# First block of a two-block decoder kernel: head transposes, rotations and index heads placed among the last three projection chunks; gate and index columns placed ahead of the values

**Trace summary.** One profiled execution on the slowest core, in us unless ns is written; L12 is line 12 of the kernel. 1 busy time (PEld: TensorE's weight loads), 2 busy tenths in 40 slices (PEclk: granted clock), 3 DMA queues, 4 the chain that ended last, 5 costly groups with the idle time before them and its releaser, 6 DMA issues.

```text
span 2018.7 us, 31221 instructions
## 1 busy us (share of the span) xinstructions
PE 1897.9 (94%) x12538; PEld 1732.6 (86%) x12538; DVE 1364.3 (68%) x2154; ACT 944.7 (47%) x1405; POOL 96.8 (5%) x104
## 2 busy tenths in 40 slices
PE   6899999898899989998998999998999899989997
PEld 5788999787799989997988889997999788879997
DVE  4476778637678876676676677777666677755445
ACT  5566444546654464444654244444444455424442
POOL 0000000000000000000003101100000001300100
PEclk9999999999999999998999799998999899979999
DMA  6215777421477767774430257775775332035552
GB/s 255 81 64 188 271 279 278 175 106 64 143 270 275 286 224 279 291 270 148 152 120 1 85 205 284 292 268 201 291 265 195 132 127 82 1 125 175 183 207 82
DMA packets 54509, 374.42 MB, mean 185 GB/s; under 512 B 6016, under 2 KB 6656, under 8 KB 12800
## 3 DMA queue, kind: packets, MB, share of 16 engines
q1 hardware_dynamic: 51536, 361.98, 48.8%
q0 software_dynamic: 2304, 9.93, 1.3%
q10 hardware_dynamic: 560, 0.99, 0.2%
HBM read 371.83 MB, written 1.05 MB: 185 GB/s over the span
## 4 chain that ended last, share of the span: by engine, by line
PE 82%; DVE 9%; ACT 6%; issue 2%; DMA 0%; ACTq 0%; SPq 0%; DVEq 0%
PE bank L686 15%; PE bank L687 14%; PE bank L688 14%; PE bank L807 5%; PE bank L808 5%; PE bank L809 5%; PE bank L741 4%; PE bank L743 4%; PE bank L742 4%; DVE w_lo L1780 2%; PE bank L1230 1%; PE bank L1240 1%; ACT w_hi L1313 1%; PE bank L946 1%; DVE scratch L2266 1%
## 5 line engine op out<-in xcount | busy, mean ns | idle before, releaser
L686 PE MATMUL bank<-hT_hi,w_hi 128*128 128x256 f32 x2432 | 702.0, 289 | 12.1 <-DVE hT_lo L2213 9.4
L687 PE MATMUL bank<-hT_lo,w_hi 128*128 128x256 f32 x2432 | 696.0, 286 | 0.0
L688 PE MATMUL bank<-hT_hi,w_lo 128*128 128x256 f32 x2432 | 695.6, 286 | 0.0
L1780 DVE TENSOR_TENSOR w_lo<-raw,w_hi 128x2048 fp32r<-128x2048 f32 (+4 forms) x270 | 604.4, 2243 | 98.6 <-ACT w_hi L1313 98.5
L1313 ACT ACTIVATE w_hi<-raw 128x2048 fp32r<-128x2048 f32 (+4 forms) x270 | 505.5, 1875 | 167.4 <-PE bank L809 118.4
L686 PEld LDWEIGHTS bank<-hT_hi,w_hi 128*128 128x128 f32 x2432 | 472.4, 194 | 24.8 <-issue 16.7
L687 PEld LDWEIGHTS bank<-hT_lo,w_hi 128*128 128x128 f32 x2432 | 473.2, 195 | 2.8 <-issue 0.5
L688 PEld LDWEIGHTS bank<-hT_hi,w_lo 128*128 128x128 f32 x2432 | 473.0, 194 | 0.2
L807 PE MATMUL bank<-w_hi,hid_hi 128*128 128x512 f32 x528 | 206.7, 391 | 2.1 <-DVE hid_lo L1846 2.1
L808 PE MATMUL bank<-w_lo,hid_hi 128*128 128x512 f32 x528 | 206.2, 391 | 0.0
L809 PE MATMUL bank<-w_hi,hid_lo 128*128 128x512 f32 x528 | 205.4, 389 | 0.0
(11 more groups left out here) (380 smaller groups left out, 2119.3 us busy)
## 6 DMA issues: line engine op xcount, KB each, us to landing
raw<-in_wb SPq DMA_DIRECT2D x158, 1024.0 KB, 4.8
raw<-in_wa SPq DMA_DIRECT2D x94, 1024.0 KB, 4.9
scratch<-in_wm SPq DMA_DIRECT2D x72, 1024.0 KB, 7.0
raw<-in_wb SPq DMA_DIRECT2D x8, 940.0 KB, 4.6
raw<-in_wb SPq DMA_DIRECT2D x4, 936.0 KB, 4.6
lnw<-in_ln_g POOLq DMA_DIRECT2D x6, 512.0 KB, 4.3
lnw<-in_ln_b POOLq DMA_DIRECT2D x6, 512.0 KB, 5.3
scratch<-in_c SPq DMA_DIRECT2D x5, 512.0 KB, 3.6
```

The lines of the kernel that those rows point to most:

```text
L686: nc.tensor.matmul(out, ah, bh, start=(i == 0), stop=False)
L687: nc.tensor.matmul(out, ah, bl, start=False, stop=False)
L688: last = nc.tensor.matmul(out, al, bh, start=False, stop=(i == n - 1))
L1780: nc.vector.tensor_tensor(w_lo[:, slot, 0:width], raw[:, raw_slot, 0:width], w_hi[:, slot, 0:width].bitcast(F32), ALU.subtract).then_inc(l ...
```

**Starting point.**

- time, median of 3 (lowest to highest): 2012.86 us (2006.04 to 2013.57)
- profiled execution: its own time / its span: 2020.51 us / 2018.7 us
- mean granted TensorE clock: 0.965 of full
- TensorE busy (share of the span): 1897.9 us (94%)
- VectorE busy: 1364.3 us (68%)
- ScalarE busy: 944.7 us (47%)
- first layer's stretch from 70.5 us to 101 us: TensorE busy: 9.06 + 11.05 + 4.71 of 30.5 us

**Task.**

```python
SEQ, D_MODEL, DEPTH = 256, 1024, 2
def first_block(x, ...):
    for i in range(DEPTH):
        h = rmsnorm(x, norm1_g[i])
        x = x + hybrid_mixer(h, w_in[i], ...) @ w_out[i]      # the change is in here
        x = x + conv_glu_ffn(rmsnorm(x, norm2_g[i]), ...)
    return rmsnorm(x, final_g)
def hybrid_mixer(h, w_in, ...):
    (a_q, a_kc, a_vc, a_ks, a_vs, a_kw, a_vw, a_g, b_q, b_k, b_v, b_iq, b_ik, b_iw,
     c_q, c_k, c_v) = split(h @ w_in)          # 1024 x 2615
    # rotations of a_q, a_ks, a_kw, b_q, b_k, c_q, c_k (64 wide) and of b_iq, b_ik (32 wide)
    # compressed, selected and window attention (a), gated by sigmoid(a_g)
    # b: score = sum over 8 index heads of b_iw * relu(b_iq . b_ik); attention over the 64 best keys
    # c: dilated attention, 6 heads
# second_block: again two layers (modulation, gated feed-forward, token mixer); the change leaves it alone
```

**Patch.** The columns `ag` (gates) and `iw` (index weights) move ahead of the value columns, so that they leave the last chunk. On TensorE steps 0 and 1 go into the middle of chunk 8, step 2 into the middle of chunk 9, steps 3 and 4 run after chunk 9, and steps 5 to 9 and index heads 0 to 4 lie alternately between the products of chunk 10 (by contraction step, 0 to 15). Step 10 and heads 5 to 7 follow. VectorE rotates ahead of the last chunk's remainder and empties step 10; ScalarE has a new order.

```diff
-for _n in ("aq", "ks", "kw", "bq", "bk", "cq", "ck", "iq", "ik", "kc", "vc", "vs", "vw", "bv", "cv", "ag", "iw"):
+for _n in ("aq", "ks", "kw", "bq", "bk", "cq", "ck", "iq", "ik", "kc", "vc", "ag", "iw", "vs", "vw", "bv", "cv"):
...
-        TB_AFTER = {A_WIN - 3: (0, 1), A_WIN - 2: range(2, 5), A_WIN - 1: range(5, len(TB) // 2)}
-        PJ_TB = TT * -(-(COL["kc"] + 2 * HD) // HW)
+        TB_WITH = {1: (5,), 3: ("ix", 0), 4: (6,), 6: ("ix", 1), 7: (7,), 9: ("ix", 2), 10: (8,), 12: ("ix", 3), 13: (9,), 15: ("ix", 4)}
+        PJ_TB = TT * -(-COL["vs"] // HW)
...
+                def turn_blocks(b):
...
+                def index(h):
...
+                def between(c):
+                    if c == 0:
+                        turn_second()
+                    if c == 2 * PAIRS_A - 2:
+                        turn_blocks(0)
+                        turn_blocks(1)
+                    if c == 2 * PAIRS_A - 1:
+                        turn_blocks(2)
...
+                    token_half(G, c % RING, c % 2, free, (A, 0) if c < 2 else None, width, lambda c=c: between(c))
+                turn_blocks(3)
+                turn_blocks(4)
...
+                for i in range(TT):
...
+                    for k in range(KT):
...
+                        at = TB_WITH.get(i * KT + k, ())
+                        if len(at) == 1:
+                            turn_blocks(at[0])
+                        elif at:
+                            index(at[1])
+                turn_blocks(10)
+                for h in range(5, IDX_H):
+                    index(h)
...
+                hi_a(A_WIN - 1)
+                blocks_out(0)
+                blocks_out(1)
+                tile_out(last_pair, 0)
+                blocks_out(2)
+                tile_out(last_pair, 1)
+                copies_of_keys()
+                blocks_out(3)
+                blocks_out(4)
+                for n in range(5):
+                    blocks_out(5 + n)
+                    index_out(n)
+                act.wait_ge(chunk_mm, split + (A_WIN + NEW))
+                at = WIN_A_AT[A_WIN - 1]
+                nc.scalar.activation(pj[:, :, at:at + LAST_A], G[0][:, 0:TT * LAST_A].rearrange("p (t n) -> p t n", t=TT),
+                                     ACT.Copy).then_inc(A["pj"], 1)
+                for h in range(5, IDX_H):
+                    index_out(h)
...
-                for c in range(1, A_WIN):
+                for c in range(1, A_WIN - 1):
                     lo_a(c)
...
                 rotate(COL["aq"], ROT_H, HD, "h", A["rope_h"])
+                lo_a(A_WIN - 1)
...
-                dve.wait_ge(A["pj"], due(A, "pj", A_WIN))
                 nc.vector.tensor_scalar(ags, pj[:, :, COL["ag"]:COL["ag"] + 15], -80.0, None, ALU.max).then_inc(A["gate"], 1)
...
+                def last_keys():
+                    dve.wait_ge(A["blk"], due(A, "blk", len(TB) // 2))
+                    dve.wait_ge(A["zero"], due(A, "zero", 6))
+                    for k in range(2):
+                        for half in range(2):
+                            rows = slice(half * HD, (half + 1) * HD)
+                            last = nc.vector.tensor_copy(keys_of(T_CK + 1 + k, half)[rows, :], PT[0][rows, k * SEQ:(k + 1) * SEQ])
+                    last.then_inc(A["keys"], 1)
...
                     last.then_inc(A["ix_acc"], 1)
+                    if h == 4:
+                        last_keys()
```

More of the change, by code:

```diff
@@ L162 @@
     "zero": 6, "tp": 12, "blk": 11, "ix": 8, "s": 21, "pt": 21, "o": 21, "ckv": 1, "cs": 1, "cpt": 1, "co": 1,
-    "tp_hi": 32, "pj": 11, "blk_ev": 11, "dup": 4, "ix_relu": 8, "gate_e": 1, "e": 21, "pt_ev": 21, "cg_e": 1,
+    "tp_hi": 32, "pj": 11, "blk_ev": 10, "dup": 4, "ix_relu": 8, "gate_e": 1, "e": 21, "pt_ev": 21, "cg_e": 1,
     "dila_e": 1, "cexp": 1, "cpt_ev": 2, "ss": 6, "std": 2, "rstd": 4, "xn": 4, "tp_lo": 32, "rope_i": 1, "rope_h": 1,
-    "rw": 2, "gate": 1, "ix_acc": 8, "nm": 21, "o_ev": 8, "cg": 1, "cgel": 1, "ckv_ev": 1, "dila": 1, "cnm": 1,
-    "cp": 1, "x": 8,
+    "rw": 2, "gate": 1, "ix_acc": 8, "keys": 1, "nm": 21, "o_ev": 8, "cg": 1, "cgel": 1, "ckv_ev": 1, "dila": 1,
+    "cnm": 1, "cp": 1, "x": 8,
 }
@@ L425, in build @@
             "cexp", "cp", "cpt", "cpt_ev", "co", "zero", "s", "nm", "e", "pt", "pt_ev", "o", "o_ev",
-            "dila", "dila_e", "dve", "x", "c1", "cv1", "cv2")}
+            "dila", "dila_e", "dve", "x", "keys", "c1", "cv1", "cv2")}
         B = {n: sem("b_" + n) for n in (
@@ L865, in turn_second @@
                     turn_tile(A, xn, 1, 1)
[L867 to L896, removed]
@@ L899, in _ @@
-                pe.wait_ge(A["blk_ev"], due(A, "blk_ev", T_IK // 2 + 1))
-                for h in range(IDX_H):
+                def turn_blocks(b):
+                    if b == 0:
+                        pe.wait_ge(A["pj"], due(A, "pj", PJ_TB))
+                    if b == 2:
+                        pe.wait_ge(A["rope_i"], due(A, "rope_i", 1))
+                    if b == 3:
+                        pe.wait_ge(A["dup"], due(A, "dup", len(DUP)))
+                    if b >= 2:
+                        pe.wait_ge(A["blk_ev"], due(A, "blk_ev", b - 1))
+                    for k in range(2):
+                        name, first, width_, copies = TB[2 * b + k]
+                        for i in range(TT):
+                            src = pj[:, i, COL[name] + first:COL[name] + first + width_]
+                            if copies > 1:
+                                src = dup[:, i, DUP.index(2 * b + k), :]
+                            last = nc.tensor.transpose(PT[b % 2][:, k * SEQ + i * P:k * SEQ + (i + 1) * P], src, ident)
+                    last.then_inc(A["blk"], 1)
@@ L901, in _ @@
+                def index(h):
+                    if h == 0:
+                        pe.wait_ge(A["blk_ev"], due(A, "blk_ev", T_IK // 2 + 1))
                     if h >= 2:
@@ L906, in _, with free @@
                                      start=True, stop=True).then_inc(A["ix"], 1)
+                def between(c):
[6 more added lines that the diff above has]
+                        turn_blocks(2)
+                for c, width in enumerate(WIN_A[:2 * PAIRS_A]):
+                    pe.wait_ge(lo_done, split + (c + 1 + NEW))
+                    def free(i, c=c):
+                        if c >= 2:
+                            pe.wait_ge(A["pj"], due(A, "pj", c - 1 + i))
+                    token_half(G, c % RING, c % 2, free, (A, 0) if c < 2 else None, width, lambda c=c: between(c))
+                turn_blocks(3)
+                turn_blocks(4)
+                c, width = 2 * PAIRS_A, LAST_A
+                pe.wait_ge(lo_done, split + (c + 1 + NEW))
+                pe.wait_ge(A["pj"], due(A, "pj", c - 1))
+                for i in range(TT):
+                    rows, out = slice(i * P, (i + 1) * P), G[0][:, i * width:(i + 1) * width]
+                    for k in range(KT):
+                        cols = slice(k * width, (k + 1) * width)
+                        ah, al, bh, bl = hT_hi[:, k, rows], hT_lo[:, k, rows], w_hi[:, c % RING, cols], w_lo[:, c % RING, cols]
+                        nc.tensor.matmul(out, ah, bh, start=(k == 0), stop=False)
+                        nc.tensor.matmul(out, ah, bl, start=False, stop=False)
+                        last = nc.tensor.matmul(out, al, bh, start=False, stop=(k == KT - 1))
+                        if (i, k) == (TT - 1, KT - 1):
+                            last.then_inc(chunk_mm, 1)
+                        at = TB_WITH.get(i * KT + k, ())
[6 more added lines that the diff above has]
+                    index(h)
                 def scores(u):
@@ L984, in _ @@
                 pe.wait_ge(A["pj"], due(A, "pj", A_WIN))
-                pe.wait_ge(A["blk_ev"], due(A, "blk_ev", len(TB) // 2))
+                pe.wait_ge(A["blk_ev"], due(A, "blk_ev", len(TB) // 2 - 1))
+                pe.wait_ge(A["keys"], due(A, "keys", 1))
+                pe.wait_ge(A["pj"], due(A, "pj", A_WIN))
                 pe.wait_ge(A["ix_relu"], due(A, "ix_relu", IDX_H))
@@ L1427, in _ @@
                 hi_a(1)
[L1428 to L1438, removed]
-                        act.wait_ge(chunk_mm, split + (c + 1 + NEW))
[L1440 to L1472, removed]
@@ L1474, in _, with tile_out, blocks_out @@
-                for h in range(IDX_H):
+                def tile_out(c, i):
+                    if i == 0:
+                        act.wait_ge(tile_mm, l * A_TILES + c // 2 + 1)
+                    else:
+                        act.wait_ge(chunk_mm, split + (c + 1 + NEW))
+                    nc.scalar.activation(pj[:, i, WIN_A_AT[c]:WIN_A_AT[c] + WIN_A[c]], G[i][:, 0:WIN_A[c]], ACT.Copy).then_inc(A["pj"], 1)
+                def blocks_out(b):
+                    act.wait_ge(A["blk"], due(A, "blk", b + 1))
+                    two = [2 * b, 2 * b + 1]
+                    if two[0] in TURNED and two[1] in TURNED:
+                        to = TURNED.index(two[0])
```

(34 more changed lines are left out.)

**After the run.** Run time stayed within half a per cent, down by 0.22%.

| | before | after |
|---|---|---|
| time, median of 20 runs (lowest to highest) | 2014.51 us (2006.04 to 2017.46) | 2011.01 us (2004.76 to 2012.91) |
| ratio after / before, 95% interval | | 0.9978 (0.997 to 0.9986) |
| profiled execution: own time / span | 2020.51 / 2018.7 us | 2004.76 / 2003.0 us |
| granted TensorE clock in it | 0.965 | 0.973 |
| stage, first layer | 32.57 us | 30.09 us |

The ratio is a gain of 0.22%, about 4.4 us. The two profiled spans are 15.7 us apart. The two stages make up 2.48 + 4.01 us of that; the other 9.2 us lie outside the stage, in code that the change leaves alone. Before's profiled execution was slower than any of its 20 timed runs, after's was the fastest of its 20, and the granted clock differs.

What follows compares the result with a forecast made beforehand. It took the stage as bound by three engines handing over small pieces, none full, with a serial tail. An earlier first unit, 1.85 us a layer, gave 3.7 us over two layers: 2009 us, between 2002 and 2015 us.

Steps and rivals of the forecast that it cites:

- 3.7 us saved: Both layers' stages: first attention unit starts near 101.5 us, 1.85 us earlier per layer, 3.7 us over two layers.
- The last chunk starts near 82.2 us: TensorE, first layer: step 4 no longer waits, so the last chunk starts near 82.2 us, against 82.60 us before.
- the earlier rotation: VectorE, ahead of the last chunk's remainder: claimed to gain little, with step 3 staying near 81.0 us.
- Step 5 comes too early ... stalls TensorE for 1.2 us: Inside the last chunk: step 5 needs step 3's bank, which ScalarE empties until about 84 us; TensorE stalls 1.2 us.
- 11.5 us together: TensorE's last chunk: its own 5.83 us, five transposes of about 0.5 us and five index heads at 0.66 us.
- nearly idle: Kernel before, last chunk alone from 82.60 to 88.43 us: ScalarE and VectorE claimed to have almost no work.
- The tail: After head 4's sum at 96.4 us: key copies, three sums, gates' small steps, first unit near 101.5 us.
- Four key copies, an estimated 1.5 us: VectorE emptying step 10 after head 4's sum: 1.5 us, then three sums at 0.85 us, reaching 100.4 us.
- Each of the ten pieces waits about 0.5 us more: Strongest way to slower: woven pieces wait for ScalarE or VectorE, 5 us a layer against 1.85 gained, 2019 us.

**Why the prediction was right, and which terms were off.**

The main cause of the measured gain is that this stage became shorter in both layers: 30.09 us instead of 32.57 us from ScalarE's copy of chunk 7's second tile to the first attention unit. Twice 2.48 us is 4.96 us; the runs gave 0.22%, about 4.4 us, at an equal mean granted clock (0.9696 over the changed kernel's 20 runs, 0.9697 over 31 runs of the one before). The code between the two stages took 326.67 us before and 326.14 us after, so the gain does not come from there. The prediction said 3.7 us saved and 2009 us in all, no difference beyond 0.5%; the median was 2011.01 us against 2014.51 us. The class and the range were right and the path was seen in good part, but which piece earns the time was not: the prediction gave 0.4 us a layer to an earlier chunk and the rest to pieces woven into it. Measured, 1.10 us came from the earlier chunk, 1.61 us from letting heads and transposes alternate, 0.58 us from the rest of the new order, and weaving cost 0.81 us. That these add up near the forecast is in part luck.

**"The last chunk starts near 82.2 us", 0.4 us earlier: the mis-sized term.** It started 1.10 us earlier, 10.73 us after the stage's start against 11.83 us. The mechanism was seen (ScalarE must empty chunk 9's second tile before it copies the keys), but each piece was taken too long. That tile was copied 8.18 us after the start, not 8.33. The four key copies followed at once, so step 3 started 9.89 us after the start and not 10.23, and steps 3 and 4 then ran in one piece of 0.84 us, where 1.2 us had been allowed. Before, they and a wait of 0.46 us between them took 1.53 us. With the rotations put back behind the last chunk's remainder the stage was 0.40 us longer in the first layer, so the earlier rotation is part of this term, and the prediction had it as worth little. (In the second layer of that run it was 0.91 us longer, but there the granted clock was 0.57 for 4 us.)

**"Step 5 comes too early ... stalls TensorE for 1.2 us": right.** The trace has 1.26 us. With step 5 woven three contraction steps later the wait was 0.17 us and the stage 1.04 us shorter, so the stall lay almost fully on the path.

**The last chunk with five steps and five heads in it, "11.5 us together": right.** The prediction's own terms (5.83 + 5 x 0.5 + 5 x 0.66) add up to 11.6 us; TensorE took 12.72 us with the stall, 11.46 us without it. That is also why weaving earned so little: while the chunk runs TensorE is full, so pieces put into it push the rest back by their own length. With nothing woven, but steps and heads still alternating, the stage was 29.28 us, shorter by 0.81 us than woven. ScalarE was not "nearly idle" beside the chunk in the kernel before, as the prediction had it: it was busy for 2.26 of those 5.8 us, VectorE for none. Not woven, ScalarE started later and ran 0.54 us further behind TensorE by head 4's relu. So the early start was worth 0.54 us against 1.35 us by which TensorE came later to step 10, the stall of 1.26 us above all. With the stall out of the way the woven order had the shortest stage of all, 29.05 us, 0.23 us less than not woven.

**What did earn the time besides the earlier chunk: alternation.** With nothing woven, all transposes ahead of all heads as before the change, and the rest of the change in place, the stage was 30.89 us; alternating took it to 29.28 us. VectorE's sums (0.85 us a head in one run) then fall into the time in which ScalarE empties the transposes. The prediction never priced this apart from the weaving, and credited their sum to the woven chunk.

**The tail: right, in part by luck.** "Four key copies, an estimated 1.5 us" took 1.72 us and three sums 2.45 us; from the end of head 4's sum to the first unit 5.18 us passed, 5.1 in the forecast. The copies were 0.2 us longer than forecast and the sums 0.1 us shorter, which made up for half of it. With these copies given back to ScalarE the stage was 30.24 us, 0.15 us longer, and VectorE idled 1.68 us in their place, since head 5's relu then waited behind them on ScalarE (it started at 94.84 us and not at 93.51, with both stages starting within 0.01 us of each other). The table load that ends ScalarE's part (ACT_TABLE_LOAD at 96.71 us in the changed kernel's profile) took 1.28 us. The Trainium skill, page "ScalarE: Activation LUTs", section "What ACT_TABLE_LOAD costs", gives about 1283 ns; this trace agrees.

**"Each of the ten pieces waits about 0.5 us more", 2019 us: did not happen.** From the second woven transpose step on, no wait of TensorE's inside the chunk shows; ScalarE waited for TensorE instead, 0.2 to 0.8 us a piece.

**What the prediction left out: the granted clock.** It took the stage for the time. For this pair that held. It did not hold for two better stages: with nothing woven (29.28 us) the kernel took 2016.87 and 2017.81 us, with step 5 later (29.05 us) 2015.95 us, all at a mean clock of 0.964. The other variants did not follow their stages either: with all transposes ahead of all heads (30.89 us) 2016.13 us at 0.9667, with step 10 on ScalarE (30.24 us) 2008.01 us at 0.9717. So what each piece is worth is shown in the stage, and not in the kernel's time. Whether the changed kernel's wait pattern keeps the clock up, or the others happen to meet the wrong moment, no run settles. That the lower clock goes with the order of the work is shown by two sets of runs for the changed kernel (mean clock 0.9696 both times) and two for the one with nothing woven (0.9642 and 0.9641); why is not. So the changed kernel is the faster of these by its clock and not by its stage, and the gain over the kernel before counts on a clock that the change happened to leave as it was.

**What to carry to other kernels.**

Work woven into a chunk is free only where the engine that carries it has gaps there; on a full engine it only changes the order, and its value is what starts earlier on the others (here 0.23 us a layer, once the first woven piece no longer stalled). Look first for an order that lets two other engines work side by side (here: heads between transposes), and place the first woven piece behind the release that it waits for. Where two versions differ by a few microseconds in 2000, compare the stage in the trace and the granted clock over many runs: each can point the other way.

**What the runs showed of the hardware.**

- One kernel's runs spread with the granted clock: the kernel with nothing woven took 2008.12 to 2032.58 us at mean clocks of 0.969 to 0.957, about 1.9 us for each 0.001 by a straight line through its first ten runs.
- After 2.08 us of idle TensorE the granted clock stayed at 1.00 in one profile of the kernel with nothing woven and fell to 0.50, the lower of its two levels (1.2 of 2.4 GHz), within about a microsecond in another. There it stayed at half for 27.3 us although TensorE was busy all the time; 64 of the 120 matmul records in it are of 30 columns. The Trainium skill, page "TensorE: Matmul & The Clock Gate", section "What's actually happening", says that activity releases the throttle. Here being busy by the profile did not do so: the measurement is 27.30 us busy in 27.30 us at 0.51.
- In the first block that stretch is the only long one that a profile caught; that the other long runs of that kernel, and those with step 5 later, have the same is likely from their clocks, not shown. The second block, which the change leaves alone, has long ones in every profile looked at: in the kernel before the granted clock was 0.50 from 1128 to 1151 us, with TensorE busy for 9.42 of the 10.00 us from 1130 us on.
- Shorter falls come and go between profiles of one kernel. In the changed kernel's first profile the granted clock was 0.50 from 454 to 456 us, behind an idle TensorE of 1.86 us; in its second profile no microsecond of that part was below 0.98. In the kernel before, TensorE's waits of 2.16 and 0.46 us before steps 3 and 4 were the same in both layers, and only the second layer's was followed by such a fall, from 441 to 445 us.
